# Moving eight projection steps of z from the SSD scan to the place between the scan and the branch products

## What was changed

The scan takes four steps of z's projections a chunk instead of five, two ahead of the state product and two at the end. Both halves of z's last tile (16 steps) stand behind the scan, instead of its second half alone. ScalarE reads the second half of the tile before it behind the scan, the last tile's first half ahead of yh(1), and its second half ahead of yh(3) instead of ahead of yh(1). VectorE's z_gate(NX - 2) and the split of the first branch weights (lo(NPROJ)) move out of the last chunk to behind the scan, and z_gate(NX - 1) and y_gate(NX - 1) to behind y_lo(NX - 2).

```diff
--- before.py
+++ after.py
@@ -548,9 +548,9 @@
         SEQ_N = 2 + NXBC * (CONV - 1)
 
 
-        STEPS = (2 * (NX - 1) - 1) * KT // TT
+        STEPS = 2 * (NX - 2) * KT // TT
         FIRST_STEPS = (STEPS + 1) // 2
-        z_ready = [[(1 + q // 2, q % 2) for q in range(2 * (NX - 1) - 1) if (KT * (q + 1) - 1) // STEPS == c - 1]
+        z_ready = [[(1 + q // 2, q % 2) for q in range(2 * (NX - 2)) if (KT * (q + 1) - 1) // STEPS == c - 1]
                    for c in range(TT)]
         z_ready[0] = [(0, 0), (0, 1)]
 
@@ -707,9 +707,11 @@
                     if c + 1 < TT:
                         decays(c + 1)
                         load_exp(c + 1)
-                z_half(NX - 1, 0)
+                z_half(NX - 2, 1)
                 for j in range(NX):
                     if j == 1:
+                        z_half(NX - 1, 0)
+                    if j == NX - 1:
                         z_half(NX - 1, 1)
                     act.wait_ge(y_gated, g * NX + j + 1)
                     act.activation(yh[:, j, :], yT[:, j, :], ACT.Copy, scale=gcol[:, 0, j:j + 1]).then_inc(yh_made, 1)
@@ -823,12 +825,16 @@
                 dve.wait_ge(y_skipped, g * TT + TT)
                 y_gate(0)
                 y_gate(1)
+                z_gate(NX - 2)
                 for j in range(NX):
                     y_lo(j)
                     if j == 0:
+                        lo(NPROJ)
+                    if j + 2 < NX - 1:
+                        y_gate(j + 2)
+                    if j == NX - 2:
                         z_gate(NX - 1)
-                    if j + 2 < NX:
-                        y_gate(j + 2)
+                        y_gate(NX - 1)
                 lo(NPROJ + 1)
                 dve.wait_ge(acc_zeroed, 3)
                 for n in range(NBR):
@@ -912,7 +918,7 @@
                         pe.matmul(ps_x[:], b_tok[:], x_dec[:].rearrange("p h d -> p (h d)"),
                                   start=True, stop=True).then_inc(st_done, 1)
                     z_steps(c * STEPS + FIRST_STEPS, (c + 1) * STEPS)
-                z_steps(TT * STEPS, TT * STEPS + KT)
+                z_steps(TT * STEPS, 2 * KT * (NX - 1))
 
                 def branch(n, b, k):
                     i = NPROJ + n // 2
```

## What the kernel has to compute

```python
def ssd_branch(z, xbc, dt_raw, conv_w, conv_b, dt_bias, a_log, d_skip, ssd_norm_g):
    b, s, _ = xbc.shape
    xbc = jax.nn.silu(causal_dwconv(xbc, conv_w, conv_b))
    xs, Bm, Cm = jnp.split(xbc, [SSD_INNER, SSD_INNER + SSD_GROUPS * SSD_STATE], axis=-1)
    ...
    y = ssd_chunked(xs * dt[..., None], dt * A, Bm, Cm) + d_skip.astype(jnp.float32)[:, None] * xs
    y = y.reshape(b, s, SSD_INNER) * jax.nn.silu(z.astype(jnp.float32))
    return rmsnorm(y, ssd_norm_g).astype(z.dtype)
...
    u = g_pool * (y_pool @ w_branch_pool) + g_ssd * (y_ssd @ w_branch_ssd)
```

## Where the time went without the edit

| | before |
|---|---|
| median of 3 runs | 2032.8 us (2031.9 to 2033.35) |
| the profiled execution | 2030.67 us, its span 2029.0 us |
| PE busy | 1878.0 us (93%) |
| DVE busy | 936.0 us (46%) |
| ACT busy | 519.6 us (26%) |
| POOL busy | 490.8 us (24%) |
| PE waits for yl (first branch products), 4 groups | 25.2 us, 16 times |

### Profiler output for the unedited kernel

How to read it: one execution, slowest core, us unless ns; L and a number is a source line. 1 busy time by engine, 2 the same in 40 slices (tenths; PEclk the granted TensorE clock), 3 DMA queues, 4 the chain that set the end, 5 groups by cost and what they waited for, 6 DMA issues and landing times. The chain is left out here.

```text
span 2029.0 us, 26117 instructions
## 1 busy us (share of the span) xinstructions
PE 1878.0 (93%) x9165; PEld 1245.4 (61%) x9165; DVE 936.0 (46%) x1190; ACT 519.6 (26%) x946; POOL 490.8 (24%) x476
## 2 busy tenths in 40 slices
PE   5879989999998999889999999896899999999993
PEld 2458768877886887668788888686433333333331
DVE  2746665665567366737623132644433323323233
ACT  2323422441244124413321111311011111111112
POOL 0010720261046005400000000100344444444442
PEclk9989999999999999989999999897699999999997
DMA  9832312222231213221122221544999999799995
GB/s 318 272 98 59 103 46 73 73 89 61 58 90 64 74 52 104 73 98 42 52 73 63 61 72 31 175 149 147 407 400 376 390 396 390 285 391 390 396 385 186
DMA packets 198438, 358.40 MB, mean 177 GB/s; under 512 B 16902, under 2 KB 125142, under 8 KB 198342
## 3 DMA queue, kind: packets, MB, share of 16 engines
q1 hardware_dynamic: 175046, 304.13, 41.3%
q0 software_dynamic: 14064, 28.77, 5.2%
q10 hardware_dynamic: 9234, 24.16, 3.8%
HBM read 335.22 MB, written 29.90 MB: 180 GB/s over the span
## 5 line engine op out<-in xcount | busy, mean ns | idle before, releaser
L104 PE MATMUL p_pair<-p_hT_hi,p_w_hi 128*128 128x512 f32 x1024 | 416.2, 406 | 17.0 <-POOL p_w_lo L595 14.2
L106 PE MATMUL p_pair<-p_hT_hi,p_w_lo 128*128 128x512 f32 x1024 | 401.1, 392 | 0.0
L105 PE MATMUL p_pair<-p_hT_lo,p_w_hi 128*128 128x512 f32 x1024 | 400.8, 391 | 0.0
L1864 PE MATMUL p_up<-p_ring,p_xT 128*64 128x512 f32 x1504 | 336.0, 599 | 0.7 <-ACT p_xT L1765 0.7
L104 PEld LDWEIGHTS p_pair<-p_hT_hi,p_w_hi 128*128 128x128 f32 x1024 | 193.6, 189 | 65.1 <-issue 27.1
L1864 PEld LDWEIGHTS p_up<-p_ring,p_xT 128*64 128x64 f32 x1504 | 104.5, 138 | 198.9 <-issue 197.8
L105 PEld LDWEIGHTS p_pair<-p_hT_lo,p_w_hi 128*128 128x128 f32 x1024 | 193.7, 189 | 45.2 <-issue 6.7
L106 PEld LDWEIGHTS p_pair<-p_hT_hi,p_w_lo 128*128 128x128 f32 x1024 | 193.4, 189 | 41.5
L1875 PE MATMUL p_y<-p_w,p_sT 128*64 128x512 f32 x768 | 175.4, 598 | 1.0 <-ACT p_sT L1773 1.0
L1808 DVE SCALAR_TENSOR_TENSOR p_th<-p_th,p_up 128x256 f32<-128x256 f32 x47 | 19.8, 421 | 337.4 <-ACT p_th L1769 337.4
L1817 DVE COPY p_w<-p_ring 128x1024 f32<-128x1024 f32 x188 | 130.7, 695 | 37.4 <-PE p_y L1875 37.0
(11 more groups left out here) (329 smaller groups left out, 2712.1 us busy)
## 6 DMA issues: line engine op xcount, KB each, us to landing
p_ring<-in_w SPq DMA_DIRECT2D x384, 512.0 KB, 15.9
p_raw<-in_w_in SPq DMA_DIRECT2D x64, 512.0 KB, 4.1
p_ada<-in_ada_w SPq DMA_DIRECT2D x24, 1024.0 KB, 8.1
p_seg<-acs_rows ACTq DMA_DIRECT2D x32, 512.0 KB, 4.2
p_x<-in_x SPq DMA_DIRECT2D x16, 512.0 KB, 8.7
p_raw<-in_w_branch_ssd SPq DMA_DIRECT2D x16, 512.0 KB, 3.4
p_exp_l<-exp_rows ACTq DMA_DIRECT2D x56, 128.0 KB, 2.9
acc_ssd<-p_acc SPq DMA_DIRECT2D x8, 512.0 KB, 2.7
```

What stands on the lines that cost most here:

```text
L104: pe.matmul(out, hi, rhs_hi, start=start, stop=False)
L105: pe.matmul(out, hi, rhs_lo, start=False, stop=False)
L106: return pe.matmul(out, lo, rhs_hi, start=False, stop=stop)
L1864: mm = pe.matmul(ps_up[h * BLOCK:(h + 1) * BLOCK].rearrange("t (m n) -> t m n", m=2), xT[:, k % 4, k // 4], w[:, :, h], start=(k == 0), st ...
```

## A guess before measuring

TensorE was taken to bound the SSD phase, its work unchanged; hidden waits would save about 0.6 to 2.8 us a group, 2 to 11 us over four groups, likeliest 5 us: 2027.5 us, range 2020 to 2036.

## On the chip

About level: a run takes 0.32% more time than it did.

| | before | changed |
|---|---|---|
| median | 2032.64 us (8 runs) | 2038.0 us (8 runs, 2035.13 to 2045.23) |
| ratio | | 1.0032, 95% interval 1.0021 to 1.0043 |
| profiled execution | 2030.67 us, span 2029.0 us | 2045.23 us, span 2043.6 us |

The change makes the kernel slower by 0.3%, some 5.4 us.

What follows compares the result with a forecast made beforehand.

Steps and rivals of the forecast that it cites:

- the scan would shorten by eight steps of 0.7 us: In the scan: TensorE drops eight projection steps, up to 5.6 us a group, with eight more steps behind the scan.
- 0.9 us of new stalls: In the scan: the shorter chunk meets VectorE's z gate and weight split in chunk 4 and ScalarE's first decays.
- the strongest way to a slower kernel: Scan: decays' load, mask, exponentials take nearly 7.2 us, chunk doesn't shrink; about +2 us a group, 2041 us; slower 0.15.
- TensorE begins the branch products at about the same place: Behind the scan: start within about 2 us of before; the 4.0 us wait and half-speed stretch stay.
- the later yl tiles would be ready: In the branch products: TensorE's wait for the later yl tiles goes, 2.3 us a group.
- y_gate(2) might fall under GpSimd's sum of squares: Behind the scan: overlap stretches such a VectorE instruction from 1.2 to 3.4 us, deciding between the two savings.
- the smaller of two savings: Per group: about -0.6 us against -2.8 us, decided by whether y_gate(2) falls under GpSimd's sum of squares.

## Afterwards

### Why the prediction was wrong

The forecast was 2027.5 us, 0.25% faster; the kernel took 2038.0 us against 2032.6, 0.3% slower.

**The main cause.** Taking one of five projection steps (0.7 us) out of each chunk uncovered work on the other engines that the five steps had just hidden, and the scan got no shorter. From the first chunk's start to the last's it took 50.5 us a group in the profiled execution, against 50.3 before, where 45.3 us was to be had. With the load of the decays issued earlier and one weight split moved to another chunk, the changed kernel took 2022.7 us and its scan 45.3 us, 15.3 us less in all, while the tail (from the last chunk's start to the next group) stayed within 0.3 us. In the kernel before the same two moves, made one at a time, were worth 2.1 and 1.9 us, so some 11 us or more of the 15.3 are what the change cost; both together were not run there. Those 11 us are the whole of the loss and more: without them the kernel would have come out, by this estimate, some 6 us faster than before, about where the forecast had it.

Where the time went: in the profiled execution the four scans took 20.8 us more than with both moves, and 14.9 of them lie in chunk 5 (10.2 us in all four groups, against 6.5; chunks are counted from 0). There two causes meet.

*The round of the decays.* ScalarE issues the load of the next chunk's decays behind its exponentials; the load lands, GpSimd masks it and then, in program order, scales the state, which VectorE needs before TensorE may begin the next chunk. In the changed kernel, second group:

```profile
411.72 0.40 ACTq L649 DMA_DIRECT2D p_seg<-acs_rows  x1
...
418.21 0.48 ACTq L649 DMA_DIRECT2D p_seg<-acs_rows  x1
```

```profile
415.70 1.09 POOL L607 TENSOR_SCALAR_AFFINE_SELECT p_seg<-p_seg 128x1024 f32<-128x1024 f32 x1 [1.15 <-DMA p_seg<-acs_rows]
416.76 1.05 POOL L620 TENSOR_TENSOR p_state<-p_state,p_gs 128x512 f32<-128x512 f32 x1
```

```profile
417.91 0.69 DVE L802 TENSOR_TENSOR p_state<-p_x,p_state 128x512 f32<-128x512 f32 x1 [0.75 <-POOL p_state L620]
```

From issue to issue it is 6.5 us here, and 7.2 to 7.4 in the fourth group of that execution, where the chunks took as long: GpSimd's mask began 4.0 us behind the issue here, and 4.6 to 4.9 us behind it there. A chunk of 7.2 us hides that; one of 6.5 us doesn't. Issued half a run of exponentials earlier, the same load left every chunk from chunk 2 on at 6.5 us but chunk 5 (7.6 us), and took 11.6 us off (2038.0 to 2026.4 us). With five steps a chunk it took off 2.1 us. This agrees with the Trainium skill, "DMA: Bandwidth & Descriptors", rules for kernel authors, which advises to issue a DMA early, compute, and wait on its semaphore late.

*The collision on VectorE.* One z gate and one weight split stand at the end of chunk 4, 1.6 and 2.1 us in this trace, and push back the state's late turn further:

```profile
424.56 0.69 DVE L802 TENSOR_TENSOR p_state<-p_x,p_state 128x512 f32<-128x512 f32 x1 [0.78 <-POOL p_state L620]
425.17 1.62 DVE L768 SCALAR_TENSOR_TENSOR p_zT<-p_cvb,p_zT 128x1024 f32<-128x1024 f32 x1
426.71 2.06 DVE L735 TENSOR_TENSOR p_w_lo<-p_raw,p_w_hi 128x1024 fp32r<-128x1024 f32 x1
428.69 0.68 DVE L790 TENSOR_TENSOR p_x_dt<-p_x,p_gs 128x512 f32<-128x512 f32 x1
429.29 1.21 DVE L793 TENSOR_TENSOR p_seg<-p_seg,p_cb 128x1024 f32<-128x1024 f32 x1
```

TensorE waits 1.96 us for the last of these and then runs at a granted clock of 0.66 for 5 us, so that this chunk takes 10.25 us instead of 6.5: 2.0 us of wait and 1.8 us of clock. The gate and the split stood in the same chunk before, too, and cost a wait of 0.52 us. Of the 1.44 us more, 0.81 come from the decays, which are ready 5.25 us behind the chunk's start instead of 4.44, and 0.63 from TensorE, which with one step less ahead of them gets there 3.29 us behind it instead of 3.92.

With the split alone moved by one chunk the kernel took 2030.5 us, 7.5 us less. The two savings alone add up to 19.1 us and together give 15.3. Chunk 5 shows the overlap: it takes 10.2 us, 7.0 with the split moved, 7.6 with the load moved and 6.5 with both, and the fall of the clock, gone in the profiled execution of each, can be saved only once.

**The steps of the prediction, one by one.**

- That the scan would shorten by eight steps of 0.7 us, 5.6 us a group, less 0.9 us of new stalls: this step failed. The places were named rightly (the gate and split in chunk 4, the first decays), the size of the stalls was not. The first decays cost 0.4 us a group (waits of 0.18 and 0.25 us); chunk 5, behind the gate and the split, cost 3.7 us by itself. Of all the chunks together some 5 us a group could be won back in the profiled execution, and about 15.3 / 4 = 3.8 us by the medians. The 0.9 us had no term for the fall of the clock behind a wait (1.8 us), and the round of load, mask and exponentials was held to be hidden in the sum.
- That this round, near 7.2 us, might keep the chunk from shrinking (2041 us) was given as the strongest way to a slower kernel, at 15%. It happened in part: chunks 2 to 4 took 6.5 to 6.9 us in three groups and 7.2 to 7.4 us in the fourth, so they did shrink where the load landed sooner, and most of the loss lies in chunk 5, where the round and the collision add up. That the measured time lies only 3 us from 2041 is luck to that extent. The trace of before held a sign: in the second group four of GpSimd's seven masks waited 0.65 to 1.33 us for their load, on an engine whose next instruction is the state's. Three of them:

```profile
411.01 1.09 POOL L607 TENSOR_SCALAR_AFFINE_SELECT p_seg<-p_seg 128x1024 f32<-128x1024 f32 x1 [1.33 <-DMA p_seg<-acs_rows]
417.91 1.09 POOL L607 TENSOR_SCALAR_AFFINE_SELECT p_seg<-p_seg 128x1024 f32<-128x1024 f32 x1 [1.01 <-DMA p_seg<-acs_rows]
...
432.81 1.09 POOL L607 TENSOR_SCALAR_AFFINE_SELECT p_seg<-p_seg 128x1024 f32<-128x1024 f32 x1 [0.88 <-DMA p_seg<-acs_rows]
```

- That TensorE begins the branch products at about the same place (within 2 us) and still waits about 4 us, with the half-speed stretch behind it: the wait (4.46 us against 4.0) and the stretch were right, the place was not. Counted from the scan's start in the second group it began them at 70.9 us instead of 66.2, because the scan had not shortened; with the load and the split moved it was 66.5 us.
- That the later yl tiles would be ready and about 2.3 us a group of waits go: right. From the first branch product to the next group it is 47.4 us instead of 50.0.
- That y_gate(2) might fall under GpSimd's sum of squares: it did (3.42 us). The prediction tied the smaller of two savings to that, 0.6 us a group against 2.8. What it was worth isn't shown: with the load and the split moved, y_gate(2) took 3.42 us as well, and the kernel was some 2.3 us a group faster than the one before, or 1.3 us if what the two moves gave there is taken off, which lies between the two figures. The stretching from 1.2 to 3.4 us is read from rows of this case: the last y_gate, with no GpSimd instruction beside it, took 1.23 us. The Trainium skill, "GPSIMD Engine Reference", key points, says that GpSimd shares its SBUF interfaces with VectorE and that VectorE instructions with two SBUF inputs contend with it, and the trace agrees.
- The tail grew by 2.6 us a group where eight more steps stand in it, one less in its chunk (4.9 us): about half was hidden in waits. Reading z's half earlier, to shorten the 4.46 us wait, made the kernel 12.5 us slower than the changed one (2050.5 us): the wait fell to 1.25 us, but TensorE then waited 4.96 us for the last yl, and the half-speed stretch moved behind it, where it made each tail some 2.2 us longer.

What stays open: why executions of the changed kernel spread over 10 us (2035 to 2045). In the slowest of them one group of four had chunks 2 to 4 at 7.2 to 7.4 us by the round of the decays, and in another run the same wait in chunk 5 was followed by a fall of the clock in some groups and not in others (below); of the other executions there is no trace.

### What to carry to other kernels

Before taking filler work out of a loop whose busiest engine is never idle, add up every round that crosses engines and a DMA (issue, landing, each instruction up to the next issue) and compare it with the new length of the loop, not with the old one: idle time "until the DMA" on an engine in that round is the warning. A helper's extra work is best put one piece per iteration, and a wait inside a dense TensorE stretch is to be priced with the clock it may lose behind it (here 2.0 us became 3.7). A long wait that can't be removed does least harm where the slow stretch behind it still runs ahead of another wait.

### What the runs showed of the hardware

A TensorE wait of 1.96 us in the midst of dense work was followed by a stretch at a granted clock of 0.66, while waits of 0.5 to 0.8 us at the same place in the kernel before, and of 1.0 to 1.1 us in the changed kernel with the load moved, were followed by none. The windows of the latter, the wait and the 3.4 us behind it:

```profile
423.60:424.60 1.00, 0.00 (x1) 0.00 (x0) 1.00 (x2) 0.01 (x1) 1.00 (x2) 1.00 0.33 104
424.60:428.00 3.40, 3.39 (x25) 2.44 (x26) 1.94 (x3) 2.64 (x9) 3.40 (x4) 1.00 0.66 221
```

In the run with z's half read earlier, a wait of 1.25 us was followed by no fall either and one of 4.96 us by a granted clock of 0.63. In that same run the wait of 1.94 us in chunk 5 came in all four groups, and the chunk took 10.2 us in two of them (granted clock 0.66 over the 5 us behind the wait in the second group) and 8.6 us in the other two (1.00 in the third group, no fall), so one and the same wait may or may not be followed by a fall.
